# Modulation products on TensorE in four column groups, and forget-gate terms of two heads side by side

## The chip, the cores and the metric

One NeuronCore of one Trainium2 chip runs the whole program in one launch. The time is that of the device, in microseconds (us), as the median of several executions. Engines are named as in the profile: PE is TensorE (PEld its weight loads), DVE VectorE, ACT ScalarE, POOL GpSimd, SP the SyncE, which issues the loads of weights.

## What is computed

Two models in a row on 256 tokens of 1024 features, all in fp32. The first has two layers, with LayerNorm, modulation of shift, scale and gate from a condition vector, attention (differential and dilated heads; block-sparse and forgetting heads) and a gated feed-forward. The second has two layers over 512 tokens (256 and 256 of context), each with two gated feed-forward blocks around an attention, and two condition vectors, one for either half. The parts that the change touches:

```python
ada = jax.nn.silu(c) @ w_ada[l] + b_ada[l]                  # first model: 1024 x 6144 a layer
sh1, sc1, g1, sh2, sc2, g2 = jnp.split(ada, 6, axis=-1)
h = x * (1.0 + sc1) + sh1
...
m = jax.nn.silu(cond) @ w_ada + b_ada                       # second model: 1024 x 9216 a layer, two vectors
...
log_f = jax.nn.log_sigmoid(fd + forget_b)                   # fd = h @ w_in[:, 3072:3080], 8 heads
cum = jnp.cumsum(log_f, axis=-1)
s = einsum(q, k) + cum[q_pos] - cum[k_pos]                  # causal softmax, then values
```

## The kernel before

Activations lie transposed, features on partitions: X, and its two parts H_hi and H_lo in fp32r. Weights stream from memory in chunks of 1 MB through four slots (raw_weights); a chunk has four pieces of 128x512. Of each piece ACT makes the high part (weight_hi, L1168) and DVE the low part (weight_lo, L640), one chunk ahead of PE, and PE makes three fp32r products per tile: hi x hi, hi x lo, lo x hi (L845, `product`). A product has 256 columns in the first model and 512 in most of the second; there are 7,056 of the one and 5,376 of the other.

A hand-written plan lists the stages, and each engine's block walks it in the same order: setup, `ada`, and per layer `qkv`, `attn`, `proj` (output projection), a norm, `ffn_in`, `proj`, a norm. Each engine runs its own list in order; semaphores tie them. SP loads chunks in the plan's order and waits for each slot to be free.

The modulation products take 120 chunks (`ada_chunk`), each 512 columns by 512 rows of a modulation matrix, in four blocks of 128 rows; two chunks make a group of 512 columns. They are hosted: a stage's step loads one of them beside its own weights. DVE multiplies each block by the condition's column and adds (`ada` of DVE, L1456 and L1459, `ada_partial`), between its low parts, four operations a chunk for one vector and eight for two. When both chunks of a group are done (`ada_used`), PE sums over partitions with products by a column of ones (`sum_rows`), and DVE adds the bias (`columns`, L1491), which counts `ada_out`. Layers 0 and 1 have one vector, the second model two, and its last part one again. In a projection, DVE evicts a block of 256 output features after PE's last piece of it (L1626 and L1628, or L1636).

The forget logits are products of the raw fp32 chunk of 8 columns with H_hi and H_lo (`qkv` of PE). In the attention, `score(h)` makes for each of two heads, one after the other, k,q, then the term of the keys (NEGSEL by NCUM) and that of the queries (CUM by NEGSEL), all in fp32; the 8-row operands lie on partitions 0 to 7.

Of the kernel before, what the change touches and what calls it, by code (L numbers as in the profile page):

```python
# [40 lines left out]
KC = 8  # L41
# [216 lines left out]
def _build(nc, ctx, a, c, out):  # L258
# [21 lines left out]
    SILU_C = sb("silu_c", [P, 24])  # L280
# [7 lines left out]
    ACC = sb("ada_partial", [P, 2, 2, AW])  # L288
# [3 lines left out]
    FB = sb("forget_bias", [8, 1])  # L292
    NSINK = sb("neg_sink", [P, 16])
# [56 lines left out]
    CUM = BT[0:8, 8 * T:9 * T]  # L350
    NCUM = BT[0:8, 9 * T:10 * T]
    NEGSEL = BT[0:8, 10 * T:10 * T + 8 * P].rearrange("h (a p) -> h a p", a=8)
# [15 lines left out]
    ada_used, ada_sum, ada_out = sem("ada_used"), sem("ada_sum"), sem("ada_out")  # L368
# [18 lines left out]
    fg_cum, fg_sel = sem("forget_cum"), sem("forget_select")  # L387
    qn_sq, qn_sums, qn_root = Tally(sem("qknorm_sq")), Tally(sem("qknorm_sums")), Tally(sem("qknorm_root"))
# [117 lines left out]
    def qkv(w, items, n, hosted, q_n, layer):  # L506
# [12 lines left out]
        st.hosted = len(ADA)  # L519
        state.update(q_in=st.done, normed=None, hosted=st.hosted)  # L520
# [33 lines left out]
    def t5(h0):  # L554
        def bias(p, hh, qt):
# [11 lines left out]
         (2816, ("v", 768))], T, 12, T, 0)  # L567
# [11 lines left out]
         (2560, ("v", 512)), (2816, ("v", 768))], T, 8, T, 1)  # L579
# [9 lines left out]
    for l in range(DEPTH):  # L589
# [7 lines left out]
             (1280, ("k", 2)), (1536, ("v", 0)), (1792, ("v", 256)), (2048, ("kv",))], n, 8, T if last else n, 2 + l)  # L597
# [18 lines left out]
        w_out(a["w_out_2"][l], n2, 2 + l, 5, False, 0)  # L616
# [150 lines left out]
    def _(pool):  # L767
# [54 lines left out]
        for s in PLAN:  # L822
# [6 lines left out]
            elif s.kind == "qkv" and s.layer == 1:  # L829
                pool.dma_start(NEGSEL, c["neg_select"].rearrange("h (a p) -> h a p", a=8)).then_inc(fg_sel, 16)  # L830
# [10 lines left out]
    def _(pe):  # L841
        closed, one = {"at": 0}, At(None, 0, 1, 1)
# [10 lines left out]
        def ada(at, f):  # L853

            close(f(at.u).raw_order)

        def close(a):

            while closed["at"] < a // AG:
                sum_rows(closed["at"])  # L860
                closed["at"] += 1

        def sum_rows(g):
# [10 lines left out]
            ins.then_inc(ada_sum, 1)  # L874
# [8 lines left out]
        def features(at, f, grp, kt_all, k_base, xh, xl, n, width=2, left=None, ready=None):  # L883
# [3 lines left out]
            for i, pc in enumerate(ch.pieces):  # L887
# [13 lines left out]
                ins.then_inc(piece_used.sem, 1)  # L901

# [17 lines left out]
        def qkv(s):  # L920
            for it in s.items:
                ch, grp = it.chunk, it.grp
                ready = modulated(s.ready) if it is s.items[0] else None
                if it.what[0] == "forget":
                    wait_landed(pe, one, lambda _: ch)
                    w = raw_ap(ch.n, KC, 8)
                    for k in range(KC):
                        mm(B_STAT[0:8, 0:T], w[:, k, :], HH[:, k, 0:T].bitcast(F32), k == 0, False)
                        ins = mm(B_STAT[0:8, 0:T], w[:, k, :], HL[:, k, 0:T].bitcast(F32), False, k == KC - 1)
                    ins.then_inc(forget_used, 1)  # L930
                    continue
# [10 lines left out]
                if it.host:  # L942
                    ada(one, lambda _: it.host)
            if s.hosted:
                close(s.hosted)

        def ffn_in(s):
            def step(at, ready=None):
                wait_bank(at, lambda k: s.steps[k].gg)
                features(at, lambda k: s.steps[k].g, s.steps[at.u].gg, KC, 0, HH, HL, s.n, ready=ready)  # L950
                if s.host:
                    ada(at, lambda k: s.steps[k].host)
# [5 lines left out]
        def proj(s, norm):  # L958
# [8 lines left out]
            def two(at):  # L967
                for b in range(2):
# [5 lines left out]
                    if grp(at.u).host:  # L974
                        ada(at, lambda k: grp(k).host)
# [77 lines left out]
        def attn(s):  # L1053
            def score(h):
                nk, at = P * h.nb, h.qoff + P * h.qt
                forget = h in FORGET
                if h is FORGET[0]:
                    pe.wait_ge(fg_cum, 2)
                    pe.wait_ge(fg_sel, 16)
                pe.wait_ge(exp_done.sem, h.ex - 2)  # L1060
                for hh in range(2):
                    half = slice(HD * hh, HD * hh + HD)
                    o = BANK[2 * (h.n % 2) + hh]
# [357 lines left out]
    def _(dve):  # L1421
# [44 lines left out]
        def ahead_of(at, f, host=None):  # L1466

            n = len(f(at.u).pieces)
            for i in range(n):
                ahead(at, lambda k: f(k).pieces[i], split, late)  # L1470
                if host:
                    ada(at, host, i, n)
# [362 lines left out]
```

## Time and profile before

| | |
|---|---|
| median of 3 runs | 2935.88 us (2933.57 to 2938.0) |
| profiled execution | 2934.27 us, its span 2932.5 |
| PE busy | 2669.5 us (91%) |
| PEld busy | 2241.6 us (76%) |
| DVE busy | 1757.8 us (60%), of it ada_partial by L1459 441.5 |
| ACT busy | 1081.4 us (37%) |
| DMA | 413.91 MB, mean 141 GB/s |
| chunk of weights, issue to landing | 5.4 us median for the modulation's |

### The profile page before, as it was taken

How to read it: one execution, taken by the hardware profiler on the slowest of the kernel's cores; microseconds unless marked ns; L12 is line 12 of the kernel's file. 1: busy time of each engine (PE TensorE's matmuls, PEld its weight loads, DVE VectorE, ACT ScalarE, POOL GpSimd, SP SyncE). 2: the span in 40 equal slices, each digit the busy share in tenths (PEclk: the TensorE clock that was granted, in tenths of full speed). 3: DMA queues.
4: the chain of work that ended last, by engine and by line, in shares of the span. 5: the costliest groups of instructions: out<-in, count | busy, mean ns of one | idle time of the engine just before them, and what ended most of it. 6: DMA issues, size and time to landing. Idle time of an engine off the chain costs nothing. (4 is left out here: it accounts for less than half of the span.)

```text
span 2932.5 us, 39627 instructions
## 1 busy us (share of the span) xinstructions
PE 2669.5 (91%) x15387; PEld 2241.6 (76%) x15387; DVE 1757.8 (60%) x3177; ACT 1081.4 (37%) x2061; POOL 224.9 (8%) x167
## 2 busy tenths in 40 slices
PE   4768998998998799998999889999899998988899
PEld 4747997867998588886855668888688886856899
DVE  6567776537776655545748566544655433647654
ACT  2343543433443323223326442322333322316553
POOL 2000100000100201101000020000111000100110
PEclk8867998967999899999989999999999999879999
DMA  8924774903676144332720134443244433720453
GB/s 287 279 84 144 254 255 130 270 29 102 232 243 200 51 150 144 126 122 83 214 72 1 44 100 130 137 133 119 93 145 135 138 120 116 214 72 24 142 178 133
DMA packets 355603, 413.91 MB, mean 141 GB/s; under 512 B 25707, under 2 KB 292628, under 8 KB 355352
## 3 DMA queue, kind: packets, MB, share of 16 engines
q1 hardware_dynamic: 353326, 404.37, 43.3%
q0 software_dynamic: 736, 4.58, 0.5%
q8 instruction: 122, 2.00, 0.3%
q10 hardware_dynamic: 1354, 2.43, 0.2%
q14 instruction: 65, 0.53, 0.1%
HBM read 409.75 MB, written 5.27 MB: 142 GB/s over the span
## 5 line engine op out<-in xcount | busy, mean ns | idle before, releaser
L640 DVE TENSOR_TENSOR weight_lo<-raw_weights,weight_hi 128x512 fp32r<-128x512 f32 x1024 | 778.1, 767 | 929.6 <-ACT weight_hi L1168 919.6
L1168 ACT ACTIVATE weight_hi<-raw_weights 128x512 fp32r<-128x512 f32 x1024 | 633.0, 629 | 1326.2 <-PE bank L845 1192.5
L845 PE MATMUL bank<-H_hi,weight_hi 128*128 128x256 f32 (+1 forms) x2832 | 975.0, 344 | 109.6 <-POOL H_lo L806 77.6
L845 PE MATMUL bank<-H_lo,weight_hi 128*128 128x256 f32 (+1 forms) x2832 | 956.4, 338 | 0.0
L845 PE MATMUL bank<-H_hi,weight_lo 128*128 128x256 f32 (+1 forms) x2832 | 956.4, 338 | 0.0
L845 PEld LDWEIGHTS bank<-H_hi,weight_hi 128*128 128x128 f32 x2832 | 558.0, 197 | 187.6 <-issue 112.6
L845 PEld LDWEIGHTS bank<-H_hi,weight_lo 128*128 128x128 f32 x2832 | 558.4, 197 | 50.7
L845 PEld LDWEIGHTS bank<-H_lo,weight_hi 128*128 128x128 f32 x2832 | 559.7, 198 | 48.7 <-issue 0.5
L1459 DVE SCALAR_TENSOR_TENSOR ada_partial<-raw_weights,silu_c,ada_partial 128x512 f32<-128x512 f32 x616 | 441.5, 743 | 1.3 <-DVE ada_partial L1459 0.2
L845 PE MATMUL bank<-hidden_hi,weight_hi 128*128 128x256 f32 (+1 forms) x1056 | 359.0, 340 | 3.8 <-DVE weight_lo L640 3.8
L845 PE MATMUL bank<-hidden_hi,weight_lo 128*128 128x256 f32 (+1 forms) x1056 | 354.1, 335 | 0.0
L845 PE MATMUL bank<-hidden_lo,weight_hi 128*128 128x256 f32 (+1 forms) x1056 | 352.0, 333 | 0.0
L845 PEld LDWEIGHTS bank<-hidden_hi,weight_hi 128*128 128x128 f32 x1056 | 198.4, 188 | 25.3 <-DVE weight_lo L640 4.1
L845 PEld LDWEIGHTS bank<-hidden_hi,weight_lo 128*128 128x128 f32 x1056 | 198.3, 188 | 23.2
L845 PEld LDWEIGHTS bank<-hidden_lo,weight_hi 128*128 128x128 f32 x1056 | 198.0, 188 | 23.5 <-issue 1.4
L806 POOL TENSOR_TENSOR H_lo<-tmp,H_hi 128x256 fp32r<-128x256 f32 (+1 forms) x80 | 92.3, 1154 | 1587.4 <-ACT tmp L1250 1549.6
L816 POOL TENSOR_TENSOR hidden_lo<-tmp,hidden_hi 128x1024 fp32r<-128x1024 f32 (+1 forms) x66 | 121.9, 1848 | 1028.1 <-ACT hidden_hi L1290 1028.1
L845 PEld LDWEIGHTS bank<-ones,ada_partial 128*128 128x128 f32 x704 | 91.9, 204 | 20.8 <-DVEq L1464 18.8
L845 PE MATMUL bank<-ones,ada_partial 128*128 128x1 f32 x704 | 88.6, 252 | 18.3 <-DVEq L1464 18.3
L845 PE MATMUL bank<-tmp,ones 128*128 128x512 f32 (+1 forms) x164 | 74.9, 603 | 30.0 <-ACT tmp L1216 29.8
L1081 PEld LDWEIGHTS bank<-ident,probs 128*128 128x128 f32 x404 | 48.8, 155 | 69.4 <-issue 65.4
L1290 ACT ACTIVATE hidden_hi<-tmp 128x1024 fp32r<-128x1024 f32 (+1 forms) x66 | 55.9, 847 | 121.7 <-DVE tmp L1599 121.7
(165 smaller groups left out, 2124.4 us busy)
## 6 DMA issues: line engine op xcount, KB each, us to landing
raw_weights<-in_w_ada_dram SPq DMA_DIRECT2D x120, 1024.0 KB, 5.4
raw_weights<-in_w_ffn_up_dram SPq DMA_DIRECT2D x88, 1024.0 KB, 5.2
raw_weights<-in_w_ffn_in_dram SPq DMA_DIRECT2D x44, 1024.0 KB, 5.4
raw_weights<-in_w_ffn_down_dram SPq DMA_DIRECT2D x32, 1024.0 KB, 5.3
raw_weights<-in_w_in_dram SPq DMA_DIRECT2D x18, 1024.0 KB, 8.3
raw_weights<-in_w_ffn_out_dram SPq DMA_DIRECT2D x16, 1024.0 KB, 7.7
raw_weights<-in_w_in_ab_dram SPq DMA_DIRECT2D x12, 1024.0 KB, 9.4
raw_weights<-in_w_in_cd_dram SPq DMA_DIRECT2D x12, 1024.0 KB, 7.7
```

What stands on the lines that cost most here:

```text
L640: eng.tensor_tensor(WL[:, p.g % SPLIT, 0:p.kt * CW].rearrange("p (t n) -> p t n", n=CW), raw_ap(ch.n, ch.kt, CW)[:, p.k0:p.k0 + p.kt, :], ...
L806: pool.tensor_tensor(HL[:, bass.ds(t, 1), 0:s.n], T2[:, par:par + 1, 0:s.n], HH[:, bass.ds(t, 1), 0:s.n].bitcast(F32), ALU.subtract).then_ ...
L816: pool.tensor_tensor(AL[:, bass.ds(t, 2), 0:s.n], T2[:, :, 0:s.n], AH[:, bass.ds(t, 2), 0:s.n].bitcast(F32), ALU.subtract).then_inc(act_re ...
L845: return pe.matmul(o, w, x, start=start, stop=stop, skip_group_check=True)
L1081: ins = pe.transpose(bank[:, col:col + P], PR[:, 2 * (h.n % 2) + hh, P * b:P * b + P], ident[:, :])
L1168: act.activation(WH[:, p.g % SPLIT, 0:p.kt * CW].rearrange("p (t n) -> p t n", n=CW), raw_ap(ch.n, ch.kt, CW)[:, p.k0:p.k0 + p.kt, :], ACT ...
L1290: act.activation(AH[:, bass.ds(t, 2), 0:n], T2[:, :, 0:n], ACT.Copy).then_inc(act_hi.sem, 1)
L1459: ins = dve.scalar_tensor_tensor(out=acc, in0=w[:, k, :], scalar=SILU_C[:, i:i + 1], in1=acc, op0=ALU.mult, op1=ALU.add)
```

## The change

The modulation products go from DVE to PE. `silu_c` holds the three condition columns in 32 columns per block (the rest zero). For each chunk PE makes four fp32 products, one per block of rows, each with those 32 columns as the stationary part and the chunk's 512 columns as the moving part, into partitions 32k to 32k+31 of one bank: four column groups. The second chunk of a group accumulates onto the first. Then ACT copies the bank (`copy_sums`), PE transposes it in four products (`turn_sums`), and DVE adds the four parts (a reduction) and the bias (`join_sums`, `columns`), which counts `ada_out`. A group's first chunk waits on PE for `ada_out` of the group before, since both use the bank. Where a stage has taken its copy, its turning and its joining follows at fixed places: PE before a chunk's last piece, ACT after its second, DVE at the end of an item (qkv), of a step (ffn_in) or after the eviction of a block (proj). The hosting moves: 8 instead of 12 chunks in the first qkv stage, 8 for 7 in the second, 7 for 8 in the third, and 4 for none in the third output projection.

The forget logits use the chunk's high and low part (`FH`, `FL`), made by ACT and DVE, in three fp32r products per block. CUM, NCUM and NEGSEL exist twice, on partitions 0 to 7 and 64 to 71 (POOL copies them by DMA), and `score` issues the two heads' products side by side.

PE, the products and the turning:

```diff
-            nv = vectors(ADA[AG * g])
-            pe.wait_ge(ada_used, AG * (g + 1))
-            if g > 0:
-                pe.wait_ge(ada_out, g)
-            for j in range(AW // P):
-                for v in range(nv):
-                    ins = mm(B_ADA[:, j * nv + v:j * nv + v + 1],
-                             ACC[:, g % 2, v, j * P:(j + 1) * P], ones[:, 0:1], True, True)
+        def ada(ch):
+            wait_landed(pe, one, lambda _: ch)
+            g, first = ch.raw_order // AG, ch.raw_order % AG * AK
+            if first == 0 and g > 0:
+                pe.wait_ge(ada_out, g)
+            w = raw_ap(ch.n, AK, AW)
+            for k in range(AK):
+                ins = mm(B_ADA[32 * k:32 * k + 32, :], SILU_C[:, first + k, :], w[:, k, :], first == 0,
+                         first + k >= KC - AK)
+            ins.then_inc(ada_used, 1)
+            if first:
+                to_turn.append(g)
+        def turn_sums():
+            while to_turn:
+                g = to_turn.pop(0)
+                pe.wait_ge(ada_copied, g + 1)
+                for j in range(AW // P):
+                    ins = pe.transpose(B_ADA[:, P * j:P * j + P], ASUM[:, P * j:P * j + P], ident[:, :])
+                ins.then_inc(ada_sum, 1)
```

PE, in the loop over a chunk's pieces (`features`):

```diff
                 ins.then_inc(piece_used.sem, 1)
+                if i == len(ch.pieces) - 2:
+                    turn_sums()
```

PE, the forget logits (`qkv`):

```diff
-                    wait_landed(pe, one, lambda _: ch)
-                    w = raw_ap(ch.n, KC, 8)
+                    pe.wait_ge(forget_used, 1)
                     for k in range(KC):
-                        mm(B_STAT[0:8, 0:T], w[:, k, :], HH[:, k, 0:T].bitcast(F32), k == 0, False)
-                        ins = mm(B_STAT[0:8, 0:T], w[:, k, :], HL[:, k, 0:T].bitcast(F32), False, k == KC - 1)
+                        ins = product(B_STAT[0:8, 0:T], k, FH[:, k, :], FL[:, k, :], HH[:, k, 0:T], HL[:, k, 0:T],
+                                      k == 0, k == KC - 1)
```

ACT, the copy:

```diff
+        def copy_sums():
+            while to_copy:
+                g = to_copy.pop(0)
+                act.wait_ge(ada_used, AG * (g + 1))
+                act.activation(ASUM[:, :], B_ADA[:, :], ACT.Copy).then_inc(ada_copied, 1)
```

DVE, the join (`columns`):

```diff
-            dve.tensor_tensor(o, i, b, ALU.add).then_inc(ada_out, 1)
+            chain.link(dve.tensor_reduce(APART[:, :, 0:nv], parts, AX.X, ALU.add))
+            dve.tensor_tensor(AD[m][:, n * at:n * at + n, 0:nv], APART[:, :, 0:nv],
+                              b[:, :, None].broadcast_to([P, n, nv]), ALU.add).then_inc(ada_out, 1)
```

DVE, `proj`, after the eviction of a block:

```diff
                 dve.sem_inc(g.grp.tally.sem, 1)
+                join_sums()
+                if g.host:
+                    ada(g.host)
             dve.sem_inc(x_ready.sem, 1)
+            join_sums()
```

DVE, `qkv`, at the end of an item:

```diff
-                    ahead_of(one, lambda _: it.chunk, (lambda _: it.host) if it.host else None)
+                    ahead_of(one, lambda _: it.chunk)
...
+                    join_sums()
+                    if it.host:
+                        ada(it.host)
```

The order on PE in the projection of the first feed-forward, where the second of four blocks of output features ends (hidden_hi, hidden_lo: the parts of its input). Before:

```order
L845 MATMUL bank<-hidden_lo,weight_hi 128x256
L845 MATMUL bank<-hidden_hi,weight_lo 128x256
L845 MATMUL bank<-ones,ada_partial 128x1 [waits ada_out,ada_used]
L845 MATMUL bank<-ones,ada_partial 128x1 x3
L845 MATMUL bank<-X,ones 128x256 [waits evac_dve] x2
L845 MATMUL bank<-hidden_hi,weight_hi 128x256 [waits lo_done_even,evac_dve]
L845 MATMUL bank<-hidden_lo,weight_hi 128x256
```

After:

```order
L854 MATMUL bank<-hidden_lo,weight_hi 128x256
L854 MATMUL bank<-hidden_hi,weight_lo 128x256
L854 MATMUL bank<-raw_weights,silu_c 32x512 [waits ada_out,chunk_landed0]
L854 MATMUL bank<-raw_weights,silu_c 32x512 x3
L854 MATMUL bank<-X,ones 128x256 [waits evac_dve] x2
L854 MATMUL bank<-hidden_hi,weight_hi 128x256 [waits lo_done_even,evac_dve]
L854 MATMUL bank<-hidden_lo,weight_hi 128x256
```

The sums of a group stood there and waited for DVE's products; now the products of a group's first chunk stand there, and wait for ada_out of the group before, ahead of the column sums (X,ones) and of the next block.

The order on DVE at the same place. Before, from the first product of a chunk to the join of its group:

```order
L640 TENSOR_TENSOR weight_lo<-raw_weights,weight_hi 128x512 [waits hi_done]
L1459 SCALAR_TENSOR_TENSOR ada_partial<-raw_weights,silu_c,ada_partial 128x512 [waits dve_chain]
L640 TENSOR_TENSOR weight_lo<-raw_weights,weight_hi 128x512 [waits hi_done]
L1459 SCALAR_TENSOR_TENSOR ada_partial<-raw_weights,silu_c,ada_partial 128x512 [waits dve_chain] x2
L1626 TENSOR_SCALAR tmp<-bank,ada 128x256 [waits dve_chain,piece_used]
L1626 TENSOR_SCALAR tmp<-bank,ada 128x256
L1628 SCALAR_TENSOR_TENSOR X<-X,tmp 128x2x256 [waits dve_chain]
L640 TENSOR_TENSOR weight_lo<-raw_weights,weight_hi 128x512 [waits dve_chain,hi_done]
L640 TENSOR_TENSOR weight_lo<-raw_weights,weight_hi 128x512 [waits hi_done] x8
L1491 TENSOR_TENSOR ada<-bank,b_ada_cols 128x4 [waits ada_sum]
```

After, from the low parts of the second block's weights:

```order
L646 TENSOR_TENSOR weight_lo<-raw_weights,weight_hi 128x512 [waits dve_chain,hi_done]
L646 TENSOR_TENSOR weight_lo<-raw_weights,weight_hi 128x512 [waits hi_done] x10
L1644 TENSOR_SCALAR tmp<-bank,ada 128x256 [waits piece_used]
L1644 TENSOR_SCALAR tmp<-bank,ada 128x256
L1646 SCALAR_TENSOR_TENSOR X<-X,tmp 128x2x256 [waits dve_chain]
L1509 TENSOR_REDUCE ada_joined<-bank 128x4 [waits dve_chain,ada_sum]
L1510 TENSOR_TENSOR ada<-ada_joined,b_ada_cols 128x4 [waits dve_chain]
L646 TENSOR_TENSOR weight_lo<-raw_weights,weight_hi 128x512 [waits hi_done] x11
```

The join (L1509, L1510) that lets PE go on there stands behind the eviction of the block (L1644, L1646), where the products have left.

The order on PE in the forget half of the second attention, one half with 256 keys (bias: the tile that holds the cumulative sums). Before:

```order
L845 MATMUL bank<-k,q 128x256 [waits exp_done]
L845 MATMUL bank<-bias 128x256
L845 MATMUL bank<-bias 128x128 x2
L845 MATMUL bank<-k,q 128x256
L845 MATMUL bank<-bias 128x256
L845 MATMUL bank<-bias 128x128 x2
L1081 MATMUL bank<-ident,probs 128x128 [waits probs_ready,turned_copied]
L1081 MATMUL bank<-ident,probs 128x128
```

After:

```order
L854 MATMUL bank<-k,q 128x256 [waits exp_done]
L854 MATMUL bank<-k,q 128x256
L854 MATMUL bank<-bias 128x256 x2
L854 MATMUL bank<-bias 128x128 x4
L1096 MATMUL bank<-ident,probs 128x128 [waits probs_ready,turned_copied]
L1096 MATMUL bank<-ident,probs 128x128
```

The two heads' products stand side by side, where each head had all of its own first.

## Rows read from the trace of the kernel before

**Rows 1.** Stretches: us, busy us of PE, PEld, DVE, ACT, POOL, PEclk, DMA share, GB/s.

```profile
54.40:160.90 106.50, 84.33 (x624) 83.49 (x624) 65.10 (x108) 37.16 (x74) 5.51 (x8) 0.87 0.95 279
268.30:411.30 143.00, 141.76 (x1104) 139.79 (x1105) 107.40 (x175) 70.94 (x127) 18.03 (x17) 0.93 0.68 225
593.60:666.20 72.60, 68.79 (x289) 44.93 (x289) 28.07 (x128) 22.03 (x81) 0.00 (x0) 0.56 0.05 15
711.90:869.60 157.70, 151.09 (x1144) 145.41 (x1145) 127.44 (x218) 70.34 (x127) 18.02 (x17) 0.94 0.60 201
```

**Rows 2.** The same table, three short stretches inside feed-forward stages.

```profile
997.90:1041.40 43.50, 43.50 (x193) 36.01 (x193) 27.65 (x39) 13.87 (x22) 4.80 (x2) 1.00 0.45 145
2296.80:2340.30 43.50, 43.50 (x193) 36.01 (x193) 21.96 (x29) 13.35 (x22) 4.82 (x2) 1.00 0.45 145
2742.50:2786.00 43.50, 43.50 (x364) 43.50 (x364) 24.65 (x38) 23.58 (x44) 5.17 (x4) 1.00 0.58 183
```

**Rows 3.** Timeline of PE, first forget logits: start us, us, engine line op, shapes, count.

```profile
516.99 0.60 PE L845 MATMUL bank<-H_hi,raw_weights 128*8 128x256 f32 x2
517.42 0.59 PE L845 MATMUL bank<-H_lo,raw_weights 128*8 128x256 f32 x2
```

**Rows 4.** Waits of PE, 200 to 945 us: who for whom, total us, times, longest.

```profile
PE bank L845 <- DVE weight_lo L640: 16.1, 23, 2.4
PE bank L845 <- DVEq L1640: 12.2, 4, 5.3
```

**Rows 5.** Timeline of PE in the attention of the third layer.

```profile
1572.43 1.13 PE L845 MATMUL bank<-k,q 64*128 64x512 f32 x4
1573.58 1.06 PE L1081 MATMUL bank<-ident,probs 128*128 128x128 f32 x8
1574.57 1.09 PE L845 MATMUL bank<-probs_turned,v 128*64 128x128 f32 x16
```

**Rows 6.** Timeline of PE, one group of partial sums.

```profile
1041.26 0.40 PE L845 MATMUL bank<-H_hi,weight_lo 128*128 128x512 f32 x1
1041.49 1.84 PE L845 MATMUL bank<-ones,ada_partial 128*128 128x1 f32 x16
1043.20 0.48 PE L845 MATMUL bank<-H_hi,weight_hi 128*128 128x512 f32 x1
```

**Rows 7.** Timeline of all engines, end of the first feed-forward projection.

```profile
475.59 0.28 PE L845 MATMUL bank<-hidden_hi,weight_lo 128*128 128x256 f32 x1
...
475.96 0.63 ACT L1168 ACTIVATE weight_hi<-raw_weights 128x512 fp32r<-128x512 f32 x1 [0.73 <-PE bank L845]
476.62 0.69 DVE L640 TENSOR_TENSOR weight_lo<-raw_weights,weight_hi 128x512 fp32r<-128x512 f32 x1 [0.66 <-ACT weight_hi L1168]
477.23 0.87 DVE L1626 TENSOR_SCALAR tmp<-bank,ada 128x256 f32<-128x256 f32 x2
...
478.14 0.69 DVE L1628 SCALAR_TENSOR_TENSOR X<-X,tmp 128x512 f32<-128x512 f32 x1
...
479.04 1.27 PE L845 MATMUL bank<-X,ones 128*128 128x256 f32 x3 [2.31 <-DVEq L1640]
```

**Rows 8.** Stretch behind that end, columns as in 1.

```profile
479.50:486.20 6.70, 5.61 (x14) 3.11 (x12) 2.74 (x8) 2.38 (x6) 0.00 (x0) 0.50 0.00 0
```

**Rows 9.** Timeline of PE, two forget halves.

```profile
625.70 1.22 PE L845 MATMUL bank<-k,q 64*128 64x256 f32 x2
...
632.00 1.11 PE L1081 MATMUL bank<-ident,probs 128*128 128x128 f32 x4
...
633.67 0.79 PE L845 MATMUL bank<-k,q 64*128 64x128 f32 x2
...
637.40 0.69 PE L1081 MATMUL bank<-ident,probs 128*128 128x128 f32 x2
```

**Rows 10.** Timelines of DVE and of PE, start of the products.

```profile
19.41 0.49 DVE L1456 TENSOR_SCALAR ada_partial<-raw_weights,silu_c 128x512 f32<-128x512 f32 x1
...
29.70 0.95 PE L845 MATMUL bank<-ones,ada_partial 128*128 128x1 f32 x8
```

More of the change, by code:

```diff
@@ L942, in qkv @@
                 if it.host:
[L943 to L945 removed]
+                    ada(it.host)
+            turn_sums()
         def ffn_in(s):
@@ L1257, in qkv @@
                 act.wait_ge(skew_out, 48)
-            for it in s.items:
+            for i, it in enumerate(s.items):
                 if it.what[0] == "forget":
@@ L1263, in qkv @@
                     ahead(one, lambda _: p, split, late)
+                    if p is it.chunk.pieces[1]:
+                        copy_sums()
+                if i + 1 < len(s.items) and s.items[i + 1].what[0] == "forget":
+                    forget = s.items[i + 1].chunk
+                    wait_landed(act, one, lambda _: forget)
+                    act.activation(FH[:, :, :], raw_ap(forget.n, KC, 8), ACT.Copy).then_inc(fg_hi, 1)
                 used(one, lambda _: it.chunk.pieces[-1])
@@ L1304, in step @@
                     ahead(at, lambda k: s.steps[k].u.pieces[i], split, late)
+                    if s.host and i == 1:
+                        ada(s.steps[at.u].host)
+                        copy_sums()
                 hidden_hi(at)
@@ L1397, in _ @@
             elif s.kind == "ada":
+                for ch in s.chunks:
+                    ada(ch)
+                    copy_sums()
                 flush()
@@ L1602, in step @@
                 dve.sem_inc(ev_dve.sem, 1)
-            if s.host:
-                step(At(None, 0, 1, 1))
-                step(At(None, 1, 1, 1))
-                each(dve, 2, 10, unroll(s), step, chain, unroll(s) * (KC - 1))
-            else:
-                each(dve, 0, 10, 2, step)
-            step(At(None, 10, 1, 1))
+                if s.host:
+                    ada(s.steps[at.u].host)
+                    join_sums()
+            each(dve, 0, 11, 2, step)
         def proj(s):
@@ L1616, in proj @@
                 for ch in g.chunks:
-                    ahead_of(one, lambda _: ch, (lambda _: g.host) if g.host and ch is g.chunks[-1] else None)
+                    ahead_of(one, lambda _: ch)
                 used(one, lambda _: g.chunks[-1].pieces[-1])
@@ L1789, in _ @@
             elif s.kind == "qkv":
-                for it in s.items:
+                for i, it in enumerate(s.items):
                     if it.what[0] == "forget":
@@ L1793, in _ @@
                         continue
-                    ahead_of(one, lambda _: it.chunk, (lambda _: it.host) if it.host else None)
-                if s.hosted:
-                    close(s.hosted)
+                    ahead_of(one, lambda _: it.chunk)
+                    if i + 1 < len(s.items) and s.items[i + 1].what[0] == "forget":
+                        dve.wait_ge(fg_hi, 1)
+                        dve.tensor_tensor(FL[:, :, :], raw_ap(s.items[i + 1].chunk.n, KC, 8),
+                                          FH[:, :, :].bitcast(F32), ALU.subtract).then_inc(forget_used, 1)
+                    join_sums()
+                    if it.host:
+                        ada(it.host)
+                join_sums()
             elif s.kind == "ffn_in":
```

161 lines of the change are left out of this document (75 added, 86 removed).

## The prediction

> **What bounds the kernel now.** I read the table by stretches first. In the large weight stages TensorE (PE) is busy nearly all the time: 141.76 of 143.0 us in the first feed-forward-in stage, at a granted clock of 0.93 [rows 1]. Busy time alone does not say that an engine is at its limit, so the second view is the same table for three short stretches inside such stages [rows 2]. In 43.5 us PE started 193 products of 512 columns, one per 0.225 us, and 364 of 256 columns, one per 0.120 us. VectorE (DVE) was busy for 27.65 us in the first stretch and 21.96 us in the second, at the same cadence. So PE streams without a gap there, and DVE, which makes the modulation products now, is not what it waits for. Any microsecond put on PE in those stages comes out at the end.
>
> The Trainium skill's page "Trainium Kernel Development and Optimization" (section Best Practices) wants the distance to the limit judged by MFU and by the busy share of weight loads, not by that of matmuls. By that rule the 512-column stages, with weight loads busy for 36.01 of 43.5 us [rows 2], would have 17% of room and the added products would be partly free. The trace speaks against it: two 256-column fp32 records, of two passes each, take 0.43 us (516.99 to 517.42 [rows 3]), so a 512-column pass needs about 0.215 us of the 0.225 and the room is 4%. The sum goes by the trace.
>
> Where is PE not the limit? The view of what it waited for between 200 and 945 us names low parts of the weights that DVE makes late, 16.1 us in 23 waits, and the ends of projections, 12.2 us in four, the longest 5.3 [rows 4]. The first qkv stage is held by transfers (DMA share 0.95 [rows 1]).
>
> The sum is made against the profiled execution, 2934.27 us, which is 1.61 below the median 2935.88.
>
> **1. Products on PE.** Each of the 120 chunks of modulation weights now costs four fp32 products of 512 columns, with 32 stationary columns each, in four column groups. No such quadruple is in the trace. The nearest rows are pairs. Two k,q products of 512 columns in two row groups are four records in 1.13 us, and the next product starts 1.15 us after the first of them (1572.43 to 1573.58); products of value rows in two column groups make 16 records of 128 columns in 1.09 us, where eight transposes over the full width need 0.99 (1573.58 to 1574.57) [rows 5]. The lower bound is 0.86 (the two lengths alone); the upper one 2.0 (the two records of a product stand one behind the other and groups start in program order: four lengths and 0.25), or 3.7 if nothing overlaps. 16 chunks lie in the setup and the first qkv stage; the other 104 x 1.1 = **+114 us**, with nothing to hide it.
>
> The page "TensorE: Matmul & The Clock Gate" (section Measured speedup vs the span model) gives 3.07x for four row groups at 512 columns and 2.38x for three column groups. An estimate by the first figure is 4 x 0.86 / 3.07 = 1.12 us for a chunk, which would leave the sum as it is. The pair in the trace agrees with overlap; no run here has shown four groups.
>
> **2. Turning the sums.** Per group of two chunks ACT copies the 128x512 bank, about as long as it splits a piece (0.63 us [rows 7]) and beside the matmuls, and PE does four 128x128 transposes: half of the eight in 0.99 us, 0.5 us. 52 groups x 0.5 = **+26**. If ACT comes late with the copy (one piece of 256 columns lasts 1.4 us, its split and the copy 1.5), a few tenths per group are added.
>
> **3. What PE loses.** The last product before the ones-by-partial-sum products starts at 1041.26, the next one after them at 1043.20 [rows 6]; less one cadence of 0.23 that is 1.71 us for a group with two vectors (16 records), and with eight records fewer, at 0.11 each, 0.82 for one vector. Behind the first qkv stage there are 28 and 22 such groups: **-66**. DVE loses 704 operations, but by rows 2 that buys only term 6.
>
> **4. New waits in projections.** A group's first chunk waits for ada_out of the group before, and in a projection DVE joins that group only after it has evicted the block that PE has just finished, as the order shows. Behind that wait on PE stand the column sums and the next block. Its price is the tail at a projection's end: the last product starts at 475.59, ACT splits at 475.96, DVE subtracts at 476.62 and evicts from 477.23 to 478.83, and PE goes on at 479.04 [rows 7], 3.3 us after its last product has streamed. The join (a reduction and an addition of a few columns; I take 0.45 us, bounds 0.3 and 0.7) comes on top: 3.75 us. By the order it happens once in each of eight projections: **+30**. The clock may fall too: after the wait of 2.31 us at 479.04 it stood at 0.50 for 6.7 us [rows 7, 8]. 3.4 us at half clock cost 1.7 us; in most of the eight: **+12** (bounds 0 and 27).
>
> **5. New waits in qkv.** There the join stands behind the four low parts of the next chunk: 475.59 to 477.23 by the same tail, plus 0.45, less the streaming: 2.0 us. Three times in each of three qkv stages: **+18**. In the first qkv stage it lies beside the transfers. The feed-forward-in stages have no such wait: DVE joins at the end of a step, and PE has 48 more products (5.7 us) before it asks.
>
> **6. DVE no longer late.** The 16.1 us go; of the 5.3 us, 2.3 stay, as in the other projections [rows 4, 7]. The second feed-forward-in stage took 157.7 us where the first took 143.0 [rows 1]; six groups of 16 records for five of 8 explain 6.2, the listed waits 5.5, and the last 3 are waits too short to be listed. 16 + 3 + 3 = **-22**. What is late next is PE itself.
>
> **7. Forget terms.** That attention runs on PE at a clock of 0.56 [rows 1]. The scores of a half with 256 keys take 625.70 to 632.00, with 128 keys 633.67 to 637.40 [rows 9]: 6.3 and 3.7 us. With both heads side by side in two row groups they take one head's records and three changes of mode, 2.9 and 1.6. Four pairs save 4 x (3.4 + 2.1) = 22; the softmax chain between them takes back about 2: **-20** (bounds -10 and -24). The forget logits, 32 records in 6.9 us [rows 3], become 24 fp32r products at 0.12 = 2.9 us, and PE first waits some 2 us for the split of the 8-column chunk (ACT, then DVE behind four low parts): **-2**. The added copy of the cumulative sums to partition 64 stands on POOL, which has nothing behind it before the attention.
>
> **8. Start.** DVE begins the products at 19.41, while PE's own stream reaches that point at 29.70 [rows 10]; slots come free later and transfers start some 7 us later. Four chunks fewer are loaded in the first qkv stage, 4 x 3.76 = 15 us at 279 GB/s [rows 1]. Its last four items host none and are then bound by PE at 5.75 us each, so I keep **-4** (bounds -12 and +4).
>
> Sum: 114 + 26 - 66 + 30 + 12 + 18 - 22 - 20 - 2 - 4 = +86. 2934.3 + 86 = 3020 in the profiled execution, 3022 at the median; I say **3021 us**.
>
> **Rivals.** (a) Overlap falls short: 2.0 us a chunk, because a product's two records stand in program order. For it: four groups were never seen. Against it: the records of the pairs are interleaved. 104 x 0.9 = 94 more, 3115; if nothing overlapped, the change would not do what it says, and 104 x 2.6 = 270 more would give 3291. (b) The new waits are short, because DVE, freed of its products, joins early and the clock holds: terms 4 and 5 go, 3021 - 60 = 2961. Against it: the joins stand behind the eviction in DVE's own order, whatever its load. (c) Faster than before: PE's cadence is held above its floor by DVE's traffic. A 512-column product takes 0.228 us where 0.215 would do, a 256-column one 0.120 for 0.108. If DVE's relief gave back 13 and 12 ns on 5,376 and 7,056 products, that is 155 us, and 3021 - 155 = 2866; it decides from 7 ns each. Against it: the cadence is the same at 27.65 and 21.96 us of DVE work, and the final feed-forward stage, which has no products at all, shows the 0.120 too [rows 2].
>
> **How the numbers follow.** Forecast 0.72, own range 2975 to 3070 (the chunk price of 0.86 to 1.28 alone moves it by -25 and +19, clock and start by 12 and 8). Rival (a) 0.12, (b) 0.11, (c) 0.05. The range 2960 to 3085 takes in the forecast and most of (b). A measurement of this kernel tells 0.2%, about 6 us, from no change. Faster 0.05, same 0.01, slower 0.94.
>
> **What would show it.** 960 records from raw_weights and silu_c, eight per chunk, in about 1.1 us (1). Waits of PE before a group's first chunk of 3.3 to 3.8 us in projections and about 2 in qkv stages (4, 5). No waits for weight_lo in the second feed-forward-in stage, and some 154 us for its 157.7 (6). The forget halves 8 us a pair, for 13.4 (7). The same cadences of 0.120 and 0.228 us (against c). The forecast is wrong if a chunk costs under 0.6 us or over 1.6, or if PE does not wait at the group borders.

## The result and the profile after

The changed kernel takes 3016.41 us (median of four runs, 3011.77 to 3020.55) where the kernel before took 2936.94 beside it: a ratio of 1.0271, 95% interval 1.0251 to 1.029. It is slower, as forecast, and the forecast was 3021. The profiled execution is one of 3011.77 us, 77.5 above that of before.

The page of after, busy time of the engines and the row of the new products:

```profile
PE 2730.2 (91%) x15875; PEld 2182.5 (73%) x15875; DVE 1348.2 (45%) x2535; ACT 1115.8 (37%) x2122; POOL 225.9 (8%) x169
...
L854 PE MATMUL bank<-raw_weights,silu_c 128*32 128x512 f32 x960 | 135.6, 639 | 56.6 <-DVE ada L1510 53.4
```

DVE lost 410 us of work and PE gained 61. The last part of the row is the idle time ahead of the products: 53.4 us of it ended with the join on DVE. Waits of PE over the whole trace, as in [rows 4], give that as 22 waits:

```profile
PE bank L854 <- DVE ada L1510: 53.4, 22, 3.9
```

Eight of them stand in projections (3.63 to 3.91 us) and nine in the qkv stages behind the first (1.88 to 1.90), 46.6 us together; the other five, 6.8 us, stand in the setup and the first qkv stage. For weight_lo there is no wait left.

Timelines of PE, as in [rows 5, 6]: one chunk in a 512-column stage, and the turning of one group.

```profile
1090.89 0.39 PE L854 MATMUL bank<-H_hi,weight_lo 128*128 128x512 f32 x1
1091.21 1.06 PE L854 MATMUL bank<-raw_weights,silu_c 128*32 128x512 f32 x8
1092.21 0.50 PE L854 MATMUL bank<-H_hi,weight_hi 128*128 128x512 f32 x1
1092.55 0.39 PE L854 MATMUL bank<-H_lo,weight_hi 128*128 128x512 f32 x1
```

```profile
1053.84 0.39 PE L854 MATMUL bank<-H_hi,weight_lo 128*128 128x512 f32 x1
1054.07 0.60 PE L882 MATMUL bank<-ident,ada_sums 128*128 128x128 f32 x4
1054.42 0.47 PE L854 MATMUL bank<-H_hi,weight_hi 128*128 128x512 f32 x1
1054.74 0.39 PE L854 MATMUL bank<-H_lo,weight_hi 128*128 128x512 f32 x1
```

From the last product ahead to the second one behind, less two cadences, a chunk costs 1092.55 - 1090.89 - 0.46 = 1.20 us (1.19 in the 256-column stages), and a turning 0.44 (0.49). The first product behind the insertion starts about 0.1 us late itself, so the second is the one to measure to.

All engines at the end of the second block of the third feed-forward projection, as in [rows 7] (weight loads and earlier rows left out), where a group's first chunk waits for the join of the group before:

```profile
1337.19 0.39 PE L854 MATMUL bank<-hidden_hi,weight_lo 128*128 128x512 f32 x1
1337.68 0.63 ACT L1198 ACTIVATE weight_hi<-raw_weights 128x512 fp32r<-128x512 f32 x1 [2.09 <-PE bank L854]
1338.34 0.69 DVE L646 TENSOR_TENSOR weight_lo<-raw_weights,weight_hi 128x512 fp32r<-128x512 f32 x1 [2.02 <-ACT weight_hi L1198]
1338.95 1.66 DVE L1654 SCALAR_TENSOR_TENSOR X<-bank,gain_scale,X 128x256 f32<-128x256 f32 x4
1340.75 0.19 DVE L1509 TENSOR_REDUCE ada_joined<-bank 128x8 f32<-128x32 f32 x1
1340.98 0.17 DVE L1510 TENSOR_TENSOR ada<-ada_joined,b_ada_cols 128x8 f32<-128x8 f32 x1
...
1341.29 1.94 PE L854 MATMUL bank<-raw_weights,silu_c 128*32 128x512 f32 x8 [3.71 <-DVE ada L1510]
```

PE stands for 3.71 us while low part, eviction and join run one after the other, and the eight records then take 1.94 us where they take 1.06 at full clock. The table by stretches, same columns as [rows 1]: behind that wait; the second attention; the second feed-forward-in stage.

```profile
1340.80:1347.50 6.70, 6.21 (x14) 2.41 (x15) 0.31 (x2) 0.00 (x0) 0.00 (x0) 0.50 0.44 140
617.00:664.30 47.30, 43.08 (x288) 27.35 (x288) 27.26 (x129) 22.15 (x81) 0.00 (x0) 0.68 0.07 23
717.60:867.40 149.80, 147.60 (x1168) 134.92 (x1169) 84.19 (x136) 73.29 (x133) 18.06 (x17) 0.97 0.69 222
```

The attention took 72.6 us before and the feed-forward-in stage 157.7 [rows 1]. Two forget halves at half clock, as in [rows 9]:

```profile
649.82 0.80 PE L854 MATMUL bank<-k,q 64*128 64x128 f32 x4
650.55 1.22 PE L854 MATMUL bank<-bias 8*128 8x128 f32 x8
651.70 0.69 PE L1096 MATMUL bank<-ident,probs 128*128 128x128 f32 x2
...
653.37 1.23 PE L854 MATMUL bank<-k,q 64*128 64x256 f32 x4
654.53 2.08 PE L854 MATMUL bank<-bias 8*128 8x256 f32 x12
656.54 1.11 PE L1096 MATMUL bank<-ident,probs 128*128 128x128 f32 x4
```

The scores take 1.9 us with 128 keys (649.82 to 651.70) and 3.2 with 256 (653.37 to 656.54), where they took 3.7 and 6.3.

### The profile page after: what moved, and what is told of

It is laid out like the page before. It is cut to its first block and busy times, and to the rows that moved or that the text cites. A ratio compares the mean times of both kernels' runs of the same rounds, so it can differ in the third digit from the quotient of the medians.

```text
span 3010.0 us, 39788 instructions
## 1 busy us (share of the span) xinstructions
PE 2730.2 (91%) x15875; PEld 2182.5 (73%) x15875; DVE 1348.2 (45%) x2535; ACT 1115.8 (37%) x2122; POOL 225.9 (8%) x169
## 5 line engine op out<-in xcount | busy, mean ns | idle before, releaser
L854 PE MATMUL bank<-raw_weights,silu_c 128*32 128x512 f32 x960 | 135.6, 639 | 56.6 <-DVE ada L1510 53.4
L1096 PE MATMUL bank<-ident,probs 128*128 128x128 f32 x404 | 69.5, 308 | 28.4 <-DVE probs L1764 18.6
L854 PE MATMUL bank<-weight_hi,H_hi 128*128 128x256 f32 (+1 forms) x320 | 90.7, 283 | 0.0
```

The costliest lines, as they stand in the source:

```text
L854: return pe.matmul(o, w, x, start=start, stop=stop, skip_group_check=True)
L1096: ins = pe.transpose(bank[:, col:col + P], PR[:, 2 * (h.n % 2) + hh, P * b:P * b + P], ident[:, :])
```

## The experiments

**The two halves apart.** First the forget edits alone on the kernel before (POOL, PE and the split of the 8-column chunk as in the change; the products stay on DVE):

```diff
-                    if forget:
-                        sel = NEGSEL[:, 2 * h.p + hh, :]
-                        mm(o[:, 0:nk], sel, NCUM[:, 0:nk], False, False)
...
+                if forget:
+                    sel = [NEGSEL[hh][:, 2 * h.p + hh, :] for hh in range(2)]
+                    for hh in range(2):
+                        mm(o[hh][:, 0:nk], sel[hh], NCUM[hh][:, 0:nk], False, False)
```

> The kernel before with the forget-gate edits alone: split logits in fp32r, the cumulative sums and selectors on partitions 0 to 7 and 64 to 71, and both heads' products side by side. The products stay on DVE. The second attention of the kernel after took 47.3 us from its first product to the next projection where before took 72.5, so 25.2 us have gone. Theory (terms 7): this gain is of the forget edits alone, and nothing gives it back: 2937 - 25 - 2 = 2910 us, PE's granted clock in the attention about as before (0.56) or a little higher. Rival: part of the 25 us is the clock, which came in higher because the stage ahead ran differently; then 2915 to 2922 us, and the attention takes 52 to 58 us.

Measured: 2914.19 us, ratio 0.9939 (0.9918 to 0.9961), 20 us less. Then the kernel after with those edits undone, here at the logits:

```diff
-                    pe.wait_ge(forget_used, 1)
+                    wait_landed(pe, one, lambda _: ch)
+                    w = raw_ap(ch.n, KC, 8)
                     for k in range(KC):
-                        ins = product(B_STAT[0:8, 0:T], k, FH[:, k, :], FL[:, k, :], HH[:, k, 0:T], HL[:, k, 0:T],
-                                      k == 0, k == KC - 1)
+                        mm(B_STAT[0:8, 0:T], w[:, k, :], HH[:, k, 0:T].bitcast(F32), k == 0, False)
+                        ins = mm(B_STAT[0:8, 0:T], w[:, k, :], HL[:, k, 0:T].bitcast(F32), False, k == KC - 1)
```

> The kernel after without the forget-gate edits: logits as fp32 products of the raw chunk, one head after the other. Theory (the two parts add up): 3016.4 + 27 = 3043 us. Rival (the parts share a cost, as the waits before the forget scores or a clock that falls only in one of them): the sum of the two changes differs from the whole by over 6 us.

Measured: 3034.79 us, ratio 1.0343 (1.0324 to 1.0362): the products cost 100.5 us, and 100.5 - 20 is the 80 of the whole, so the halves add up. The figure of 3043 was 8 us too high, because it took the forget edits at 27 us. The rival of the first run was half right. The attention of that run by stretches, and PE at its logits:

```profile
597.50:648.30 50.80, 46.37 (x288) 29.80 (x288) 27.09 (x128) 22.12 (x81) 0.00 (x0) 0.63 0.07 21
```

```profile
524.26 0.38 PE L852 MATMUL bank<-H_hi,forget_hi 128*8 128x256 f32 x1 [9.52 <-DVE forget_lo L1813]
```

The attention lasts 50.8 us at a clock of 0.63, where after had 47.3 at 0.68: some 3.5 us of the 25 were clock. And with DVE's products still in place PE waits 9.5 us for the split logits (2.7 in after). The qkv stage with those logits takes 102.6 us where before took 99.9, so it loses 2.7 us instead of gaining 2.

**Are the four groups what makes a chunk cheap?** All four products in column group 0, one accumulating onto the other:

```diff
-                ins = mm(B_ADA[32 * k:32 * k + 32, :], SILU_C[:, first + k, :], w[:, k, :], first == 0,
-                         first + k >= KC - AK)
+                ins = mm(B_ADA[0:32, :], SILU_C[:, first + k, :], w[:, k, :], first + k == 0,
+                         first + k == KC - 1)
```

> The kernel after with the four products of a chunk all in column group 0 (partitions 0 to 31 of the bank), each accumulating onto the last; ACT copies those 32 partitions and DVE reads the one part. Theory (term 1): the four groups of the kernel after run at once, and here eight records of 512 columns stand one behind the other, 8 x 0.43 = 3.44 us in place of 0.86, so a chunk costs 2.6 us more: 104 x 2.6 = 270 us more, 3286 us. Rival (PE runs narrow products of one group as fast, or the groups overlapped only in part): 3016 to 3150 us.

Measured: 3292.87 us, ratio 1.1235 (1.1216 to 1.1254), 276 above after. Its timeline:

```profile
1152.77 0.39 PE L854 MATMUL bank<-H_hi,weight_lo 128*128 128x512 f32 x1
1153.09 3.62 PE L854 MATMUL bank<-raw_weights,silu_c 128*32 128x512 f32 x8
1156.64 0.50 PE L854 MATMUL bank<-H_hi,weight_hi 128*128 128x512 f32 x1
1156.98 0.40 PE L854 MATMUL bank<-H_lo,weight_hi 128*128 128x512 f32 x1
```

Eight records in 3.62 us for 1.06, and a chunk at 1156.98 - 1152.77 - 0.46 = 3.75 us for 1.20. So the four groups do run at once, and without that the change would have cost 356 us and not 80. The Trainium skill, page "TensorE: Matmul & The Clock Gate" (section Measured speedup vs the span model), gives 3.07x for four row groups of 512 columns. These two kernels show 3.75 / 1.20 = 3.1 for four column groups in fp32, entry and exit counted, so the trace agrees in size, though the page's figure is one for rows.

**What a second set costs.** A group's first chunk with its four products issued twice, and, in another kernel, each group's transposes issued twice:

```diff
-            for k in range(AK):
+            for k in list(range(AK)) * (1 if first else 2):
```

> The kernel after with the four products of a group's first chunk issued twice, one set behind the other; the second set writes the same values over the first. That is 52 more sets behind the first qkv stage. In the trace of the kernel after a set costs PE 1.085 us (from the last fp32r product before it to the first one behind it, less one cadence of 0.12 or 0.228 us). Theory A (the price is the two record lengths, 2 x 0.43, and about 0.2 us once per visit for the change of mode): 52 x 0.86 = 45 us more, 3061 us. Theory B (a set costs 1.09 us wherever it stands): 56 us more, 3073 us. If the four groups did not run at once: 52 x 3.4 = 177 us more.

```diff
-                for j in range(AW // P):
+                for j in list(range(AW // P)) * 2:
```

> The kernel after with the four transposes of each group's copied sums issued twice. Term 2: 52 x 0.5 = 26 us more for the 52 groups behind the first qkv stage, 3042 us, if the transposes cost what half of the eight in 0.99 us did. Rival (a large part of the 0.5 us is the change into and out of the transposes, which is paid once): 52 x 0.3 = 16 us more, 3032 us.

Measured: 3054.97 us (1.0417, 1.0396 to 1.0439), 39 above after, and 3037.47 us (1.0362, 1.0337 to 1.0387), 21 above. One row of each:

```profile
1146.16 1.92 PE L854 MATMUL bank<-raw_weights,silu_c 128*32 128x512 f32 x16
```

```profile
1061.69 1.03 PE L882 MATMUL bank<-ident,ada_sums 128*128 128x128 f32 x8
```

Sixteen records for eight add 1.92 - 1.06 = 0.86 us, the two record lengths, so theory A holds in the trace: of the 1.20 us of a chunk 0.34 are paid once per visit. The time rose by 6 us less than 52 x 0.86 at the medians, and by 5 more between the profiled executions, so 6 us is the noise of such a difference; theory B, with its 56, lies 17 off at the median. The transposes have hardly any such part: 1.03 - 0.60 = 0.43 us for four more, 52 x 0.43 = 22. Here the runs, 16 us apart among themselves, would not have told the theory from its rival; the row does.

**The waits for the join.** DVE joins after its low part for the last piece but one, in projections and qkv stages:

```diff
             for i in range(len(f(at.u).pieces)):
                 ahead(at, lambda k: f(k).pieces[i], split, late)
+                if join and i == len(f(at.u).pieces) - 2:
+                    join_sums()
```

> The kernel after, with DVE joining a group's sums after its low part for the last piece but one of the chunk, both in projections and in qkv stages, where it joined after the block's eviction (projections) or after all four low parts (qkv). Nothing else moves. Theory (terms 4 and 5): the waits of PE for the join, 8 of 3.6 to 3.9 us and 9 of 1.9 us behind the first qkv stage, are pure loss and go: 8 x 3.7 + 9 x 1.9 = 47 us, up to 5 us more where the clock had fallen behind them: 2964 to 2970 us. Rival (the waits only give ACT and DVE time for a lead, and come back as waits for low parts of weights, since the join now stands ahead of a low part): waits for weight_lo of some 10 to 25 us appear and the time is 2980 to 2995 us. Second rival (waits cost the clock too, in most of the eight, as term 4 put it): down to 2955 us.

Measured: 2941.02 us, ratio to before 1.0018 (1.0002 to 1.0035), so 75 us less than after, where the length of the waits is 47. Not one wait for weight_lo appeared between 200 and 2940 us, so the first rival falls; the second named the missing piece, the clock, and put it too low. The third feed-forward projection in after and with the early join:

```profile
1243.00:1392.10 149.10, 135.52 (x573) 103.80 (x571) 47.98 (x76) 38.29 (x61) 3.67 (x2) 0.95 0.33 108
```

```profile
1215.10:1356.20 141.10, 131.18 (x573) 102.55 (x573) 47.94 (x76) 38.29 (x61) 3.66 (x2) 0.99 0.35 114
```

One wait of 3.7 us gone, and 8.0 us less: the rest is in the clock, 0.95 of 149.1 us and 0.99 of 141.1. Over the whole trace the time lost by half clock (the stretches at 0.50, times one half) is 187 us in after and 165 with the early join, and 47 + 22 = 69 of the 70 us between the two profiled executions. This kernel holds the forget edits too, and with them alone the time was 2914.19: so even with the early join the products on PE cost 27 us.

To part the clock from the order, the waits were then left where they are and PE kept at work in them:

```diff
             if first == 0 and g > 0:
+                for _ in range(busy):                   # 16 in a projection, 8 in a qkv stage
+                    mm(BANK[5][:, 0:P], ident[:, :], ident[:, :], True, True)
                 pe.wait_ge(ada_out, g)
```

> The kernel after, with PE kept at work while it waits for the join: ahead of the wait for ada_out it multiplies the identity by itself into a bank that nothing reads there, 16 fp32 products of 128 columns (some 3.4 us) in a projection and 8 (some 1.7 us) in the qkv stages behind the first. The waits stay, only PE is no longer idle in them. The early join took 75 us from the kernel after, of which the listed waits were 47, and the clock events of the two traces differ by 22 us of lost time. Theory (the rest is the clock, which falls because PE stands idle): the added products lie inside the waits and cost 0 to 6 us, the clock holds, and the time is 3016 - 22 + 3 = 2990 to 3003 us, with a loss by half clock of about 165 us over the span where the kernel after has 187. Rival (the clock falls whatever PE does there, or the early join gained by ordering, not by the clock): 3016 to 3025 us.

Measured: 2993.45 us, ratio 1.0216 (1.0193 to 1.0238), 23 us less than after (16 by the two ratios), as the theory had it, and 167 us lost by half clock. At the same place as above:

```profile
1330.26 3.73 PE L854 MATMUL bank<-ident 128*128 128x128 f32 x32
1334.03 1.06 PE L854 MATMUL bank<-raw_weights,silu_c 128*32 128x512 f32 x8
```

The chunk's products start right behind and take 1.06 us, where they took 1.94 behind an idle wait. So PE's idleness in the wait is what brought the half clock, and it cost a third to a half as much again as the waits themselves.

**DVE's load in the kernel before.** Its scalar_tensor_tensor products narrowed to 8 columns:

```diff
-                        ins = dve.scalar_tensor_tensor(out=acc, in0=w[:, k, :], scalar=SILU_C[:, i:i + 1], in1=acc,
+                        ins = dve.scalar_tensor_tensor(out=acc[:, 0:8], in0=w[:, k, 0:8], scalar=SILU_C[:, i:i + 1], in1=acc[:, 0:8],
```

> The kernel before with DVE's scalar_tensor_tensor products narrowed from 512 columns to 8; their number, order and waits stay. The modulation sums then lack 504 of the 512 columns of all products but the first, so the output is not the model's; the time of every other instruction stays. Theory (term 6: DVE's load costs PE only where its low parts come late, 16 us between 200 and 945 us and 3 us of short waits): 2934 - 19 to -24 us, 2910 to 2915 us, cadences 0.120 and 0.228 us as before. Rival (c) (DVE's traffic holds PE's cadence above its floor): cadences fall towards 0.108 and 0.215 us, and the time by up to 155 us, to 2780 to 2860 us.

Measured: 2892.65 us, ratio 0.986 (0.9841 to 0.988), 40 us less than before, twice what the theory gave. The stretch that answers to the first of [rows 2]:

```profile
959.70:1003.20 43.50, 43.50 (x193) 36.02 (x194) 19.37 (x37) 13.89 (x22) 4.80 (x2) 1.00 0.45 145
```

The same 193 products with DVE busy for 19.37 us in place of 27.65: rival (c) falls. The 40 us do not all belong to term 6. The first qkv stage begins 7.0 us earlier (47.45 for 54.41) and the first output projection 12.6 us earlier, and what lies ahead of that projection is the start, term 8. From 980 us to the end the two kernels stay within 2 us of each other. Between the two lies this stretch, before and with the narrow products:

```profile
219.00:979.60 760.60, 684.82 (x4801) 622.44 (x4801) 514.17 (x946) 312.52 (x595) 47.67 (x48) 0.87 0.55 179
```

```profile
206.40:941.40 735.00, 668.41 (x4800) 610.21 (x4801) 424.25 (x946) 312.09 (x595) 47.68 (x48) 0.90 0.58 185
```

It is 25.6 us shorter, so term 6 is 27 us behind the first output projection. PE is idle there for 9 us less, and the time lost by half clock fell from 95 to 75 us. The waits for weight_lo and for the ends of projections [rows 4] went from 16.1 and 12.2 us to 4.7 and 9.6. That short waits for late low parts let the clock fall, as the join's waits do, fits this; it is not shown, since no run kept PE at work in them.

**A faster kernel.** The forget edits, and ten hosted chunks in the first qkv stage instead of twelve (two more in the third output projection), products on DVE:

```diff
-         (2816, ("v", 768))], T, 12, T, 0)
+         (2816, ("v", 768))], T, 10, T, 0)
...
-        w_out(a["w_out_2"][l], n2, 2 + l, 5, False, 0)
+        w_out(a["w_out_2"][l], n2, 2 + l, 5, False, 0 if last else 2)
```

> The kernel before with the forget-gate edits (2914.2 us alone) and ten chunks of modulation weights in the first qkv stage in place of twelve, two in the third output projection in place of none. Term 8 gave a chunk there 3.76 us of transfer; the kernel after, with four chunks fewer, reached the first output projection 6.7 us earlier (212.3 for 219.0). Theory (the first qkv stage is held by transfers, and a chunk less is time less): 2 x 3.76 = 7.5 us less, 2907 us. Rival (the items without a hosted chunk are bound by PE or by the splits, and the 6.7 us of the kernel after came from the earlier freeing of slots by PE's products): 2911 to 2914 us.

Measured: 2904.67 us, ratio 0.9902 (0.9885 to 0.9919), where the theory gave 2907. It beats both kernels. The first qkv stage with the wait ahead of its attention went from 106.0 us with the forget edits alone to 98.0; two chunks, 4 us each.

Last, PE kept busy in the norms of that kernel, where it waits for its input at a falling clock:

```diff
         def stats(s, before):
+            busy(8 if before.kind == "proj" else 0)
             pe.wait_ge(x_ready.sem, s.x)
...
+            busy(16 if s.n == T else 24)
```

> The forget edits and the ten hosted chunks (2904.7 us, the fastest so far), with PE kept at work in the norms: 8 fp32 products of the identity by itself (128 columns, some 0.22 us each) into an unread bank ahead of the norm's column sums, where PE stands for 2.3 us, and 16 (256 tokens) or 24 (512 tokens) behind its last sum, where it waits 5.5 or 7.7 us for the first H_lo. In the trace without them PE's clock stands at half for 162 us in the stretches that begin at these ten waits. Theory (what the waits of the kernel after taught: idle PE lets the clock fall, and the half clock behind it is what costs): the added products fit in the waits, most of these falls go, and with half of each stretch's length given back the gain is 30 to 70 us, 2835 to 2875 us. Rival (the clock falls in the norms anyway, since the added products do not cover the whole wait, and where it stands at half the products take twice their time and push the norm back): 2900 to 2925 us.

And the same fitted to the waits:

```diff
-            busy(8 if before.kind == "proj" else 0)
+            busy(8 if before.kind == "proj" and s.n == T else 0)
...
-            busy(16 if s.n == T else 24)
+            busy(20 if s.n == T else 32)
```

> The kernel of the busy norms (2900.2 us) with its added products fitted to the waits: none ahead of the column sums in the stages of 512 tokens, where PE stood only 0.7 us and 8 products of 0.22 us pushed the norm back by 1.1 us; behind the last sum 20 in place of 16, and 32 in place of 24, since 1.95 and 2.3 us of the waits were left. The loss by half clock had already fallen from 191 to 154 us there, for 4.5 us of time. Theory (most of the lost clock in the norms lay beside waits of PE for its input and was never paid): the fitting gives the 5 norms x 1.1 us back and little else, 2890 to 2898 us. Rival (the rest of the waits still lets the clock fall, and a covered wait gives all of it back): 2860 to 2885 us.

Measured: 2900.18 us (0.9868, 0.9844 to 0.9891), and fitted 2896.4 us (0.987, 0.9851 to 0.9888). Of the time lost by half clock 37 us went (193 to 156, then 147), but only 4 and 8 us of the time by medians (10 and 9 by the ratios), and none of it between the profiled executions (2902.79, then 2903.31 and 2904.97); the intervals of the two overlap that of the kernel without them. So the theory of the first, 30 to 70 us, falls. Its time is that of the rival, but not for the rival's reason, since the clock did hold. The second came out as its own theory said, 2890 to 2898. The first 22.2 us of the first feed-forward-in stage, without and with the busy norm:

```profile
257.80:280.00 22.20, 21.02 (x95) 19.05 (x96) 17.36 (x29) 9.70 (x17) 5.10 (x7) 0.55 0.17 55
```

```profile
260.60:282.80 22.20, 16.25 (x96) 14.93 (x97) 17.42 (x30) 9.80 (x17) 5.07 (x7) 0.85 0.16 53
```

PE does 95 and 96 products in the same 22.2 us at a clock of 0.55 and of 0.85. It waits there for parts of H and of the weights that others make, and at the higher clock it only idles more (16.25 us busy for 21.02). The half clock behind a norm is counted but hardly paid; behind a join's wait, with the input ready, it is paid (20 us less of it gave 16 to 23 us of time).

## Why the forecast came out, and where its terms were off

The sum was +86 for a measured +77.5 between the profiled executions. In its order:

1. Products: 1.20 us a chunk for 1.1, measured to the second product behind; 104 x 1.2 = +124 for +114. The step at fault is the end point: [rows 6] too were read to the first product behind, which hides 0.1 us of each insertion.
2. Turning: 0.44 to 0.49 us, +24 for +26. Eight full-width transposes were the right row.
3. Sums removed: by the same measure 1.80 and 0.89 us, -70 for -66.
4. Waits in projections: the list of waits shows eight of 3.63 to 3.91 us, 3.75 forecast: +30 as said. Clock: +22 with that of the qkv waits for +12. "In most of the eight" took the fall for 3.4 us at half clock each time and left the qkv waits out.
5. Waits in qkv: nine of 1.88 to 1.90 us, +17 for +18.
6. DVE no longer late: -27 by the kernel with narrowed products, counted behind the first output projection, for -22. The sum took the lengths of the listed waits, 3 us at the end of a projection and 3 us of short waits, and no clock; the narrowed products gave back 9 us of idle time in that stretch and, with it, most of 20 us of half clock, though [rows 8] stood for just such a fall behind another wait. The second feed-forward-in stage, forecast at 154 us, took 149.8.
7. Forget scores: at half clock 3.2 and 1.9 us for 6.3 and 3.7 (2.9 and 1.6 forecast). A pair of halves, from one k,q to the same of the next pair, took 7.0 us (646.33 to 653.37, at a clock of 0.61) for the 8 forecast; with all of it at half clock it would be about 8.4. The attention gained 25 us, some 3.5 of them by the clock; the logits with the wait of 2.7 us about nothing. The whole is -26 between the profiled executions of the kernel without the forget edits and of after (-18 by the medians), and -20 on the kernel before, for the -22 of the sum.
8. Start: -7 for -4; the first output projection began at 212.3 us where it was 219.0.

With these sizes the sum is 124 + 24 - 70 + 30 + 22 + 17 - 27 - 26 - 7 = +87, which is the forecast again and 10 us above the measured 77.5. Terms 1 and 4 were together 20 us too small, and the other six gave back 19. Which term the last 10 us belong to (16 with the forget edits at -20) no run tells; the set issued twice, which cost 39 us for 45, leaves room for some of it in the noise. The mechanisms were right: the overlap of four groups, the waits behind the eviction, and the clock behind them were each called and each shown by a run. That the median was met within 5 us is in part luck, since errors of 20 us stood against each other.

Of the rivals, (a) falls with the 1.20 us and the kernel of one group. (b) falls in the kernel as it stands, where all 17 waits are there; a kernel that joins earlier gains what (b) spoke of, 75 us and not 60, since (b) had the clock at 12. (c) falls with the cadence: the rival needed it 7 ns or more shorter, and where it moved at all (below) it fell by 2 ns in the 512-column projections and rose in those of 256 columns.

## What to carry to other kernels

Price a wait of TensorE at its length plus the clock behind it, but the clock only where its input is ready when it goes on: there the half clock is lost time, while in a stretch in which TensorE is fed more slowly than it runs it costs next to nothing. Where a join or a release can stand ahead of an eviction in an engine's order, put it there: here that gave back 75 of the 80 us that the change had cost. An engine that is "60% busy" may still be late in one stage; narrow its work for one run before work is moved onto the engine that bounds the rest. Here that run showed 27 us to be had behind the first output projection, against 124 + 24 - 70 = 78 us of new work on TensorE, and the fastest kernels left the products where they were.

## What the hardware showed beyond that

- Four fp32 products of 512 columns in four column groups take 1.06 us, in one group 3.62 us. A second quadruple behind the first adds 0.86 us; entering and leaving costs 0.34 us once.
- Over the last feed-forward projection, where no modulation product runs in either kernel, TensorE's 256-column products went from one per 0.118 us to one per 0.120, and the stage from 70.6 to 71.8 us. It is so in every kernel with the products on TensorE and in none with them on DVE, narrowed ones included; in the 512-column projections the order is the reverse, 0.229 and 0.227. What sets these 2 ns was not found:

```profile
2862.00:2903.00 41.00, 41.00 (x351) 41.00 (x350) 22.90 (x37) 18.74 (x30) 1.30 (x1) 1.00 0.55 179
```

```profile
2938.20:2979.20 41.00, 41.00 (x344) 41.00 (x343) 22.40 (x36) 18.58 (x30) 1.30 (x1) 1.00 0.54 173
```
